# Hybrid decoder block: the recurrence's scan moved behind the long convolution, and two GpSimd products swapped

### Which function is being tuned?

```
h = rmsnorm(x, norm_mix);  proj = h @ w_in        # 1024 -> 4 x 512 channels
x_lru, g_lru, v_cm, g_cm = split(proj)
# group A: recurrence
c = causal_depthwise_conv(x_lru, width 4)
r = sigmoid(blockdiag(c) + b_a);  i = sigmoid(blockdiag(c) + b_x)
a = exp(-8 * r * softplus(-lambda))
h_t = a_t * h_{t-1} + sqrt(1 - a_t^2) * (i * c)_t # scan over positions
y_lru = h * gelu(g_lru)
# group B: convolution module
d = causal_depthwise_conv(v_cm * sigmoid(g_cm), width 31)
y_cm = silu(layernorm(d))
x = x + concat(rmsnorm(y_lru), rmsnorm(y_cm)) @ w_out
```

### What was edited?

On VectorE, scan(u-1) leaves its place inside conv31(u) for u = 1 to 6 and is issued behind the last tap of conv31(u), ahead of the first tap of conv31(u+1). scan(6) keeps its place in conv31(7), and scan(7) stays where it was. On GpSimd, output(u-1) is issued ahead of gated(u+1) instead of behind it, for u = 1 to 6.

```diff
-        CONV4_AT, SCAN_AT, CENTRE_AT, LATE_AT = 19, 22, 16, 27
+        CONV4_AT, CENTRE_AT, LATE_AT = 19, 16, 27
...
                 g.tensor_tensor(c_lo[:, :], cv[u % 2][:, :], f32(c_hi[:, :]), ALU.subtract).then_inc(s_clo, 1)
+                if u >= 1:
+                    output(u - 1)
                 if u + 1 < UNITS:
                     gated(u + 1)
-                if u >= 1:
-                    output(u - 1)
...
-                    if u >= 1 and place == (SCAN_AT_LAST if u == UNITS - 1 else SCAN_AT):
+                    if u == UNITS - 1 and place == SCAN_AT_LAST:
                         scan(u - 1)
...
                         ins.then_inc(s_dve, 1)
+                if u >= 1 and u < UNITS - 1:
+                    scan(u - 1)
+
             for u in range(UNITS):
                 conv31(u)
```

### What did one profiled run look like?

The page is one execution under the profiler, slowest core; times in us unless marked ns, Lnnn a source line. Parts: engine busy times, 40 slices in busy tenths (PEclk is TensorE's granted clock), DMA queues, the critical chain, the costliest instruction groups (busy, mean ns, idle before and its releaser), DMA issues.

```text
span 2139.9 us, 22348 instructions
## 1 busy us (share of the span) xinstructions
PE 2058.7 (96%) x9130; PEld 1699.0 (79%) x9130; DVE 966.7 (45%) x1092; ACT 617.6 (29%) x752; POOL 656.9 (31%) x224
## 2 busy tenths in 40 slices
PE   6998998968999999999999999999999999999998
PEld 5886777847788888888888888888888888888886
DVE  5999999998654212222222222152222222222224
ACT  5355654563543211111211111141112111112112
POOL 2377266864632312121212212121212122221210
PEclk9999999978999999999999999999999999999999
DMA  5222222254862211111121212291111212121101
GB/s 157 57 79 89 79 69 89 69 183 160 285 207 87 79 42 45 54 41 57 39 59 39 59 39 59 88 317 47 49 49 39 59 39 59 39 59 39 39 0 78
DMA packets 189110, 172.41 MB, mean 81 GB/s; under 512 B 5854, under 2 KB 161502, under 8 KB 189066
## 3 DMA queue, kind: packets, MB, share of 16 engines
q1 hardware_dynamic: 189066, 171.81, 25.8%
HBM read 138.24 MB, written 33.55 MB: 80 GB/s over the span
## 4 chain that ended last, share of the span: by engine, by line
PE 82%; DVE 13%; issue 2%; DMA 1%; ACT 1%; SPq 1%; POOL 0%; DVEq 0%; ACTq 0%
PE ps L1300 23%; PE ps L1301 23%; PE ps L1302 23%; DVE acc L1189 8%; PE acc L1302 4%; PE acc L1301 4%; PE acc L1300 4%; DVE cv L1100 1%; DVE wo_lo L1126 1%; DVE cv L1115 1%; PE ps L1325 0%; PE ps L1456 0%; DVE nrs L1085 0%; DMA d_scr<-nd 0%; DVE nd L1087 0%
## 5 line engine op out<-in xcount | busy, mean ns | idle before, releaser
L1300 PE MATMUL ps<-h_hi,wf_hi 128*128 128x512 f32 x1408 | 548.6, 390 | 0.0
L1301 PE MATMUL ps<-h_lo,wf_hi 128*128 128x512 f32 x1408 | 548.4, 390 | 0.0
L1302 PE MATMUL ps<-h_hi,wf_lo 128*128 128x512 f32 x1408 | 548.4, 389 | 0.0
L657 POOL TENSOR_TENSOR wf_lo<-w_raw,wf_hi 128x2048 fp32r<-128x2048 f32 x44 | 202.7, 4606 | 757.7 <-ACT wf_hi L911 757.7
L1246 DVE TENSOR_TENSOR act_gate<-act_gate,ps 128x512 f32<-128x512 f32 x88 | 60.5, 688 | 788.5 <-PE ps L1302 788.5
L1300 PEld LDWEIGHTS ps<-h_hi,wf_hi 128*128 128x128 f32 x1408 | 264.5, 188 | 54.6
L1301 PEld LDWEIGHTS ps<-h_lo,wf_hi 128*128 128x128 f32 x1408 | 264.5, 188 | 54.6
L1302 PEld LDWEIGHTS ps<-h_hi,wf_lo 128*128 128x128 f32 x1408 | 264.5, 188 | 54.6
L1189 DVE SCALAR_TENSOR_TENSOR acc<-glu,par,acc 128x1024 f32<-128x1024 f32 x232 | 298.9, 1288 | 6.9
L1264 DVE TENSOR_TENSOR x<-x,acc 128x512 f32<-128x512 f32 x176 | 120.1, 688 | 196.1 <-PE acc L1302 196.1
L1300 PE MATMUL ps<-h_hi,w_hi 128*128 128x512 f32 x512 | 203.4, 397 | 2.4 <-DVE h_lo L1025 1.5
(11 more groups left out here) (166 smaller groups left out, 2727.0 us busy)
## 6 DMA issues: line engine op xcount, KB each, us to landing
w_raw<-in_w_gate SPq DMA_DIRECT2D x44, 512.0 KB, 4.0
w_raw<-in_w_up SPq DMA_DIRECT2D x44, 512.0 KB, 5.1
wd_raw<-in_w_down SPq DMA_DIRECT2D x22, 1024.0 KB, 4.8
w_raw<-in_w_in SPq DMA_DIRECT2D x32, 512.0 KB, 5.3
xt<-in_x SPq DMA_DIRECT2D x16, 512.0 KB, 3.8
x<-in_x SPq DMA_DIRECT2D x16, 512.0 KB, 7.2
out_block<-hn SPq DMA_DIRECT2D x16, 512.0 KB, 2.8
d_scr<-dst SPq DMA_DIRECT2D x8, 512.0 KB, 6.0
```

The source lines that it names most:

```text
L657: g.tensor_tensor(wf_lo[b][:, :, :, :], w_raw[b][:, :, :, :], f32(wf_hi[b][:, :, :, :]), ALU.subtract).then_inc(s_wlo, 1)
L1300: pe.matmul(bank, lhs[0](c), rhs[0](c), start=first, stop=False)
L1301: pe.matmul(bank, lhs[0](c), rhs[1](c), start=False, stop=False)
L1302: mm = pe.matmul(bank, lhs[1](c), rhs[0](c), start=False, stop=last)
```

### How fast was the old version?

| | |
|---|---|
| three runs | 2141.68, 2139.90, 2139.18 us; median 2139.9 us |
| the profiled execution's own time | 2141.68 us |
| its span, first to last instruction | 2139.9 us |
| mean granted TensorE clock | 0.985 of full speed |
| PE busy | 2058.7 us (96%) |
| DVE busy | 966.7 us (45%) |
| ACT busy | 617.6 us (29%) |
| POOL busy | 656.9 us (31%) |

### Faster or slower?

Change in run time: +2.2%.

The changed kernel takes 2187.84 us (median of 4 runs, 2186.64 to 2189.13), the kernel before 2139.54 us beside it (4 runs, 2138.51 to 2141.68): ratio 1.0225, 95% interval 1.0207 to 1.0243. The forecast was 2191 us. The span of the profiled execution is 2187.4 us, 47.5 us more than before.

The account below looks back on a forecast made before the run. VectorE was taken to pace the units, TensorE what follows unit 7's scan. Units 1 to 7 added 4.0 + 7.6 + 4.3 + 7.6 + 10.5 + 9.6 + 7.2 = 50.8 us to 2139.9: 2191 us (2180 to 2204; with rivals 2164 to 2206).

Parts of the forecast that it names:

- The hand-over: Ahead of the first taps of units 2 to 7, VectorE idles 4.8 us for GpSimd; net 26.1 us in all.
- TensorE held by the late scan: At each unit's second gates tile, TensorE idles 6 to 14 us because ScalarE's gates wait for the moved scan.
- The clock's loss: After each TensorE stall at the gates, the lower clock costs 2.5 us per unit before root.
- T: The end of the moved scan, from which the prediction counts times; root was forecast at T + 25.3.
- The collisions: conv4 in units 2 and 4 waits for GpSimd's split_lo: +3.6 us each, conv4 taking 7.5 us.
- Unit 5: Hand-over 4.9, a new norm_centre wait of 5.2 and conv4 0.4 us more: +10.5 us.
- Unit 6: Hand-over 4.9 us, and conv4 broken into by scan_input and split_lo(15), 4.7 us more: +9.6 us.
- Unit 7: conv4(7) waits 3.1 us for tap0, and scan(6) goes behind GpSimd's c_lo(7): +7.2 us.
- the other order: In unit 7, scan(6) wins against c_lo(7); the sum would be 48.4 us instead of 50.8.
- Only the hand-over: Rival: the lateness of root and TensorE is hidden, conv4 no longer meets GpSimd; 25 us, 2165 us; chance 0.18.
- become the bound: Rival: TensorE's clock stays low until the pair ends, about 8 us more in five units; 2231 us; chance 0.09.
- Not slower: Rival: VectorE's wait falls into time it waits anyway, only freed contention counts; -2.7 us, 2137 us; chance 0.05.

Follow-up runs that it names:

- e3: The changed kernel with conv4 at place 22 instead of 19 in units 0, 1, 2, 4, 5 and 6: 2172.74 us, ratio 1.0152.
- e9: The kernel before with only GpSimd's swap, and conv4 at place 22 in units 0 to 6: 2126.60 us, ratio 0.9933.
- e7: The kernel before with only GpSimd's swap, and conv4 at place 21 in units 0, 6 and 22 in 1, 3, 5: 2133.96 us, ratio 0.9957.
- e2: The changed kernel with GpSimd's swap undone, so only the scan is moved: 2171.73 us, ratio 1.0150.
- e1: The kernel before with only GpSimd's swap, output(u-1) ahead of gated(u+1), the scan at its old place: 2136.64 us, ratio 0.9979.

### Why was the prediction right, and where its terms were off?

**The bound.** As read: VectorE paces the units, and nothing behind them gave the loss back (46.9 us in the units, 47.5 in the span). From the end of scan(6) to the start of scan(7) 1.5 us came back: the `wo_lo` passes of VectorE there take 16.7 us and not 18.3. The part behind lost 2.5 again. At 606.08 VectorE's product of norm_scale begins half a microsecond behind GpSimd's y_lo and takes 4.08 us, where the kernel before has 2.29; the norm's sums come later, TensorE stands 1.84 us for them and not 0.16, and its granted clock is 0.50 from 620 to 622 us, where the kernel before keeps 1.00. These are readings of single executions, and no run was made to separate them.

**The hand-over.** Forecast 4.8 us each, measured 4.53 to 4.73, six times; moved scans 2.28 to 2.35 us, forecast 2.35. Units 1 and 3 have little else: +3.9 and +4.0 us (forecast +4.0 and +4.3).

**TensorE held by the late scan.** Forecast 6 to 14 us of idle; the brackets range from 6.11 to 13.18 us. In the hand-overs behind units 1 and 3:

```profile
155.94 0.77 PE L1303 MATMUL ps<-c_hi,gw_hi 128*128 128x512 f32 x1 [6.11 <-ACT uw L781]
...
288.72 0.77 PE L1303 MATMUL ps<-c_hi,gw_hi 128*128 128x512 f32 x1 [11.57 <-ACT uw L781]
```

**The clock's loss was mis-sized in part.** I took 2.5 us for each stall, from one place. In the hand-over behind unit 1, from the gates tile at 155.94 to the table load at 177.96 it was 22.0 us against 20.5 undisturbed: 1.5 us. The granted clock behind it (span, then PE, PEld, DVE, ACT, POOL, clock, DMA):

```profile
156.00:158.00 2.00, 2.00 (x5) 1.61 (x6) 0.00 (x0) 0.78 (x2) 2.00 (x2) 0.50 0.04 8
158.00:160.00 2.00, 2.00 (x8) 1.59 (x8) 0.14 (x1) 1.41 (x3) 1.94 (x4) 0.79 0.64 254
160.00:162.00 2.00, 2.00 (x11) 1.63 (x10) 1.97 (x2) 1.97 (x3) 2.00 (x1) 1.00 0.02 8
```

It was back at the upper level some 3 us after the restart; behind 365.44 in the kernel before it took over 5:

```profile
370.00:372.00 2.00, 2.00 (x9) 1.59 (x8) 1.93 (x3) 2.00 (x2) 2.00 (x4) 0.80 0.00 0
```

In the other hand-overs, read from the same gates tile to the same table load, the loss was 1.6 us behind units 3 and 4, 2.1 behind unit 5, and 2.8 behind unit 6, where the lower level lasted longest. So 2.5 us was about right at the end and 1 us too much earlier. Why the lengths differ was not tested. In units 2 and 4 root came at T + 24.3 and not 25.3, so split_lo ended 1 us earlier, and conv4(2) and conv4(4) took 6.50 and 6.76 us, not 7.5. That is nearly all of the 1.0 to 1.1 us by which units 2 and 4 were forecast too long. (The prediction's own figures, T + 33.8 less T + 30.0, give a wait of 3.8 us where its sum has 3.6; measured were 2.6 and 2.8.)

**The collisions.** Right in kind and place; e3 shows the cause. Unit 5: norm_centre waited 4.22 us for a forecast of 5.2, conv4 took 9.57 for 8.6. The sum is as forecast, and the two misses belong together: conv4 came 1.2 us early but still stood until split_lo(13) had ended, so its end stayed where GpSimd put it. Unit 6: conv4 10.17 us for 10.7. VectorE in units 5 and 6:

```profile
372.52 2.29 DVE L1079 TENSOR_TENSOR nd<-nd,ps 128x2048 f32<-128x2048 f32 x1 [4.22 <-PE ps L1354]
378.57 9.57 DVE L1100 SCALAR_TENSOR_TENSOR cv<-xl,par,cv 128x1024 f32<-128x1024 f32 x3
...
436.00 10.17 DVE L1100 SCALAR_TENSOR_TENSOR cv<-xl,par,cv 128x1024 f32<-128x1024 f32 x3
...
459.93 2.29 DVE L1087 TENSOR_TENSOR nd<-nd,nrs 128x2048 f32<-128x2048 f32 x1
```

Unit 6 was forecast 1.4 us too long; 0.5 of it is conv4, 0.2 the hand-over, and 0.8 a saving that I had not counted: norm_scale's product took 3.06 us before, beside a GpSimd operation, and takes 2.29 where GpSimd waits for the scan.

**Unit 7.** tap0 waited 3.65 us (3.1 forecast), and scan(6) waited for scan_input and then stood behind c_lo(7), as I had let it:

```profile
489.97 3.93 DVE L1100 SCALAR_TENSOR_TENSOR cv<-xl,par,cv 128x1024 f32<-128x1024 f32 x3 [3.65 <-ACT cv L770]
498.70 4.42 DVE L1115 TENSOR_TENSOR_SCAN cv<-uw,hl,su 128x1024 f32<-128x1024 f32 x1 [2.28 <-POOL su L590]
```

+7.3 us against +7.2. Here the 2.5 us for the clock was near what was lost, 2.8. Of the two orders that I had left open, c_lo(7) went first, so the 48.4 us of the other order did not come about.

**The rivals.** "Only the hand-over" would have been 25 us in all. The six waits are 27.8 us, less 3.0 by which the moved scans became shorter; the other 22 us of the units' 46.9 are, nearly all, what conv4, norm_centre, tap0 and scan(6) lost further on, less the 0.8 us of norm_scale. TensorE did not become the bound: its clock was back at the upper level 3 to 6 us behind each restart. "Not slower" is out by the idle brackets.

**How near the number was.** In the units the forecast was 3.9 us too long: 1.8 us are conv4 in units 2 and 4, 1.3 the six hand-overs with their scans, 0.8 norm_scale and 0.5 conv4 in unit 6, and 0.5 us went the other way. Behind the units, where it had put nothing, the span lost another 0.6 us, and the medians lie 0.8 us further apart than the spans. So the medians moved by 48.3 us, and part of the closeness to 50.8 is small misses that cancel. The other order of c_lo(7) and scan(6) would have given 48.4 us, which is nearer, although that order did not happen.

### What carries over to other kernels?

Ahead of moving an instruction to the end of a saturated engine's stage, list who waits for it on the other queues: here its place decided when TensorE, ScalarE and GpSimd could go on, and only 28 of 47 us were the visible wait. Taking that wait away alone gave back 16 of its 28 us, since a chain that is late keeps its time while the waiting engine's start moves forward. Where two engines block each other, a gain upstream can carry one of them into the next collision, so fix the places together (e9) rather than one by one (e7).

### What did the runs show of the hardware?

A VectorE pass with both operands in SBUF (conv4) and a GpSimd operation excluded each other in whole instructions and took turns: in e2 a GpSimd product of 2.40 us lasted 3.14 and one of 4.61 us lasted 5.59, each behind the pass under way, and three passes of 3.92 us in all lasted 10.17. The taps, with one operand in PSUM, kept a mean of 1.29 us in both kernels, with GpSimd at work beside many of them.

Ordering GpSimd so that it waits for the scan rather than works beside it made the scan 0.8 us shorter (2.28 for 3.10), and the kernel became 0.2% faster (e1), which I had not expected of a swap of two independent products.
